# Streaming-encoder block on 8 cores: the prefix sum's outer products swap their stationary and moving operands, and the work behind them is reordered

**Profile.** How to read it: one execution, slowest core, us unless ns; L and a number is a source line. 1 busy time by engine, 2 the same in 40 slices (tenths; PEclk the granted TensorE clock), 3 DMA queues, 4 the chain that set the end, 5 groups by cost and what they waited for, 6 DMA issues and landing times.

```text
span 423.0 us, 6015 instructions; the slowest of 8 cores (419.1 to 423.0 us)
## 1 busy us (share of the span) xinstructions
PE 400.2 (95%) x2131; PEld 332.4 (79%) x2131; DVE 280.0 (66%) x564; ACT 264.7 (63%) x524; POOL 0.4 (0%) x5
## 2 busy tenths in 40 slices
PE   3699999998999999999899999999999999999993
PEld 2587787787989989878678888888888899888882
DVE  3557957479798999987767675656657564554324
ACT  4478469879888888657464956365464734543313
POOL 0000000000000000000000000000000000000000
PEclk9999999999999999999999999999999999999998
DMA  7698285059556564116616585657363576576002
GB/s 212 218 279 288 71 254 199 2 166 296 187 158 201 184 208 149 52 50 227 221 51 198 150 270 178 201 169 222 119 215 123 175 270 198 186 258 198 6 0 100
DMA packets 21454, 73.04 MB, mean 173 GB/s; under 512 B 2384, under 2 KB 2864, under 8 KB 21424
## 3 DMA queue, kind: packets, MB, share of 16 engines
q1 hardware_dynamic: 21424, 72.66, 53.0%
HBM read 71.60 MB, written 1.05 MB: 172 GB/s over the span
## 4 chain that ended last, share of the span: by engine, by line
PE 73%; DVE 9%; DMA 8%; ACT 6%; issue 2%; SPq 1%; DVEq 0%; ACTq 0%
PE bank L1671 10%; PE bank L1670 10%; PE bank L1669 10%; DMA raw<-w_in 7%; PE bank L1727 5%; PE bank L1728 5%; PE bank L1726 5%; PE bank L1462 3%; PE bank L1464 3%; PE bank L1463 3%; PE bank L1308 3%; PE bank L1306 3%; PE bank L1307 3%; DVE wl L876 2%; ACT wh L504 2%
## 5 line engine op out<-in xcount | busy, mean ns | idle before, releaser
L876 DVE SCALAR_TENSOR_TENSOR wl<-raw,gains,wh 128x512 fp32r<-128x512 f32 (+2 forms) x143 | 98.5, 746 | 33.7 <-ACT wh L504 33.7
L504 ACT ACTIVATE wh<-raw,gains 128x512 fp32r<-128x512 f32 (+2 forms) x143 | 92.0, 714 | 18.1 <-DMA raw<-w_in 8.1
L1669 PE MATMUL bank<-wh,ht_hi 128*128 128x512 f32 (+1 forms) x192 | 72.7, 379 | 0.0
L1671 PE MATMUL bank<-wl,ht_hi 128*128 128x512 f32 (+1 forms) x192 | 72.3, 376 | 0.0
L1670 PE MATMUL bank<-wh,ht_lo 128*128 128x512 f32 (+1 forms) x192 | 72.2, 376 | 0.0
L1671 PEld LDWEIGHTS bank<-wl,ht_hi 128*128 128x128 f32 x192 | 36.2, 189 | 7.0
L1669 PEld LDWEIGHTS bank<-wh,ht_hi 128*128 128x128 f32 x192 | 36.2, 189 | 6.9
L1670 PEld LDWEIGHTS bank<-wh,ht_lo 128*128 128x128 f32 x192 | 36.2, 189 | 6.9
L874 DVE TENSOR_TENSOR wl<-raw,wh 128x1024 fp32r<-128x1024 f32 x22 | 26.6, 1224 | 21.7 <-ACT wh L502 21.5
L1335 PE MATMUL bank<-wh,x_hi 128*128 128x512 f32 (+1 forms) x72 | 29.5, 409 | 10.6 <-DVE wl L876 10.6
L502 ACT ACTIVATE wh<-raw 128x1024 fp32r<-128x1024 f32 x22 | 22.8, 1058 | 22.8 <-PE bank L1728 16.0
(11 more groups left out here) (213 smaller groups left out, 749.8 us busy)
## 6 DMA issues: line engine op xcount, KB each, us to landing
raw<-w_gu SPq DMA_DIRECT2D x44, 512.0 KB, 4.8
raw<-w_down SPq DMA_DIRECT2D x22, 512.0 KB, 4.8
raw<-w_in SPq DMA_DIRECT2D x19, 512.0 KB, 7.0
raw_f<-pre_feat SPq DMA_DIRECT2D x16, 512.0 KB, 4.1
raw_t<-pre_tok SPq DMA_DIRECT2D x16, 512.0 KB, 5.1
raw<-w_out SPq DMA_DIRECT2D x8, 512.0 KB, 4.8
raw<-w_kz SPq DMA_DIRECT2D x4, 272.0 KB, 3.6
raw_f<-own_feat SPq DMA_DIRECT2D x4, 256.0 KB, 7.2
```

The source lines that it names most:

```text
L504: e = act.activation(hi[:, o:o + w], raw[n % RAW_SLOTS][:, o:o + w], ACT.Copy, scale=g)
L876: e = dve.scalar_tensor_tensor(out=lo[:, c], in0=raw[n % RAW_SLOTS][:, c], scalar=g, in1=hi[:, c].bitcast(F32), op0=ALU.mult, op1=ALU.subt ...
L1669: pe.matmul(bank[:, 0:w], hi, w_hi, start=k == 0, stop=False)
L1671: e = pe.matmul(bank[:, 0:w], hi, w_lo, start=False, stop=k == KT - 1)
```

**Starting point.**

- runs: 425.93 and 457.44 us, median 441.69 us
- the profiled execution: 424.79 us, span 423.0 us on its slowest core
- cores of that execution: 419.1 to 423.0 us, granted clock 0.991 to 0.999 of full speed (2.4 GHz)
- PE / DVE / ACT busy: 400.2 / 280.0 / 264.7 us
- prefix loop, steps with `outer`: 102.7 to 185.0 us
- behind it to OUT 4: 185.6 to 213.4 us
- from there to the end: 213.4 to 423.0 us

**Task.**

```python
k_dec = kc * jnp.exp(G_tot[:, :, None] - G)                 # keys, decayed to the end of their chunk
dS = jnp.einsum('bnthk,bnthv->nbhkv', k_dec, vc)           # per chunk: 64 keys x 128 values, 4 heads
S = a_c[..., None] * S + dS_c                               # state after each chunk
o = jnp.einsum('bnthk,nbhkv->bnthv', qc, S_all)
```

**Change tried.**

1. `outer` is turned: for each of the eight blocks of 128 features the tokens stand still and 256 decayed keys move. 12 matmuls of 512 columns become 24 of 256 columns. A now stands in banks 4 to 7 as features by keys, the form that the transposes made.
2. The 16 transposes, the copies to `a_sb` and their waits are gone. ACT and DVE split A from the banks of the sum.
3. The oldest tile is no longer part of the tile with window and meta tokens; its 32 rows stand four times, and the hi and lo parts are laid out in partition groups 0 to 95 such that one matmul over 96 rows does the three products: 8 matmuls in place of 12. DVE makes the lo parts in 32 partitions.
4. The units' order becomes OUT 0, V2 0, V2 1, OUT 1, V2 2, V2 3, OUT 2 and so on. The DMAs of the own tokens (`h`) go between OUT 5, OUT 6 and OUT 7, and wait for the end of the sum through another semaphore.
5. Behind the loop PE does OUT 0 for both tiles, the oldest tile, OUT 1 for tile 0, V2 (into one bank, each quarter as soon as its part of A is split) with the chunk products ahead of its last quarter, OUT 1 for tile 1, OUT 2 and `linear_attention` in halves, OUT 3.
6. The first chunk's state is made in one operation per head from the V2 bank and a copy of the first chunk product (`ds_0`, by ACT), so one state less is stored. DVE's split of OUT 6 moves behind the states.
7. The GLA result is scaled in the order of its banks, and its four transposes start after the first two heads.

The diff, cut to its core:

```diff
-    for k in range(2):
-        units.append((("OUT", k), D, [(0, D, k)]))
+    units.append((("OUT", 0), D, [(0, D, 0)]))
     two_k("V2")
+    units.insert(len(units) - 2, (("OUT", 1), D, [(0, D, 1)]))
...
-        sp.wait_ge(outer_mm, PRE)
-        for t in range(TILES):
-            sp.dma_start(h[t][:, :], dram["own_tok"][t]).then_inc(x_own_in, 16)
         for n in range(INDEX["OUT", 5], len(UNITS)):
             load_unit(n)
+            if n < INDEX["OUT", 5] + TILES:
+                sp.wait_ge(at_mm, 4)
+                sp.dma_start(h[n - INDEX["OUT", 5]][:, :], dram["own_tok"][n - INDEX["OUT", 5]]).then_inc(x_own_in, 16)
...
-        act.wait_ge(outer_mm, PRE)
-        for g in range(2):
-            act.activation(a_sb[:, g, 0:512], B[4 + 2 * g][:, :], ACT.Copy).then_inc(a_ev_act, 1)
         for b in range(4):
             act.wait_ge(at_mm, b + 1)
             act.activation(at_hi[:, 2 * b:2 * b + 2, :], B[4 + b][:, :].rearrange("p (k c) -> p k c", k=2),
                            ACT.Copy).then_inc(at_hi_ok, 1)
+        split(until=("OUT", 5))
+        act.wait_ge(ds_mm, 1)
+        act.activation(ds_0[:, :], B[6][:, 0:2 * DV], ACT.Copy).then_inc(ds_0_ok, 1)
         split(until=("OUT", KT - 2))
...
-        dve.wait_ge(outer_mm, PRE)
-        for g in range(2):
-            dve.tensor_copy(a_sb[:, g, 512:1024], B[5 + 2 * g][:, :]).then_inc(a_ev_dve, 1)
+        split()
         for b in range(4):
+            if b == 2:
+                split()
             dve.wait_ge(at_hi_ok, b + 1)
...
-        split(until=("OUT", KT - 2))
-        dve.wait_ge(w_used, RING_INDEX["V2", 3] + 1)
+        split(until=("OUT", KT - 3))
+        dve.wait_ge(v2_mm, 1)
+        dve.wait_ge(ds_0_ok, 1)
         for hd in range(GLA_HEADS):
...
-            e = dve.tensor_copy(state[0][rows, g, :], B[4 + g][rows, hd % 2 * DV:hd % 2 * DV + DV])
+            e = dve.scalar_tensor_tensor(out=state[0][rows, g, :], in0=B[4][rows, o:o + DV],
+                                         scalar=decay[0][rows, 2 * g:2 * g + 1], in1=ds_0[rows, DV * g:DV * g + DV],
+                                         op0=ALU.mult, op1=ALU.add)
...
+        split()
...
-            for half in range(2):
-                out = B[4 + 2 * g + half][:, :]
-                c = slice(512 * half, 512 * half + 512)
-                pe.matmul(out, kd_hi[b][rows, k], t_hi[i][rows, c], start=j == 0, stop=False)
-                pe.matmul(out, kd_hi[b][rows, k], t_lo[i][rows, c], start=False, stop=False)
-                e = pe.matmul(out, kd_lo[b][rows, k], t_hi[i][rows, c], start=False, stop=j == PRE - 1)
+            for k in range(4 * g, 4 * g + 4):
+                out, f = B[4 + k // 2][:, k % 2 * KEYW:k % 2 * KEYW + KEYW], slice(k * P, k * P + P)
+                if j == PRE - 1:
+                    e = pe.matmul(out, t_hi[i][OLD_ALL, f], kd_hi[b][OLD_ALL, :], start=False, stop=k % 2 == 1)
+                    if k % 2:
+                        e.then_inc(at_mm, 1)
+                    continue
+                pe.matmul(out, t_hi[i][:, f], kd_hi[b][:, :], start=j == 0 and k % 2 == 0, stop=False)
+                pe.matmul(out, t_hi[i][:, f], kd_lo[b][:, :], start=False, stop=False)
+                e = pe.matmul(out, t_lo[i][:, f], kd_hi[b][:, :], start=False, stop=False)
...
-        pe.wait_ge(a_ev_act, 2)
-        pe.wait_ge(a_ev_dve, 2)
-        for k in range(KT):
-            for g in range(2):
-                o = k % 2 * 256 + g * P
-                e = pe.transpose(B[4 + k // 2][:, o:o + P], a_sb[:, g, k * P:k * P + P], ident)
...
+        outer(PRE - 1, 0)
+        outer(PRE - 1, 1)
+        ready(("OUT", 1))
+        out_unit(1, 0)
...
         for k in range(KT):
             if k % 2 == 0:
+                pe.wait_ge(at_lo_ok, k // 2 + 1)
                 ready(("V2", k // 2))
+            if k == 6:
+                chunk_products()
...
+        out_unit(1, 1).then_inc(w_used, 3)
         ready(("OUT", 2))
         out_unit(2, 0)
+        pe.wait_ge(st_ok, CHUNKS // 2)
+        linear_attention(0)
         out_unit(2, 1).then_inc(w_used, 1)
-        pe.wait_ge(st_ok, CHUNKS // 2 + 1)
-        linear_attention(0)
+        pe.wait_ge(st_ok, CHUNKS)
+        linear_attention(1)
         ready(("OUT", 3))
         out_unit(3, 0)
-        pe.wait_ge(st_ok, CHUNKS + 1)
-        linear_attention(1)
-        pe.wait_ge(gla_ok, 1)
-        turn_mix(TILES, mix_gla[0], OB[0][0])
+        turn_gla(0)
         out_unit(3, 1).then_inc(w_used, 1)
```

More of the change, by code:

```diff
@@ L48 @@
 PRE = PRE_FULL + 1
-EDGE_META, EDGE_OLD = 64, 96
-OLD = slice(EDGE_OLD, P)
+EDGE_META = 64
+OLD_ROWS = 32
+OLD, OLD_LO_T, OLD_LO_K, OLD_ALL = (slice(a, b) for a, b in ((0, 32), (32, 64), (64, 96), (0, 96)))
 TAU = 16.0
@@ L233, in program @@
         at_hi, at_lo = sbuf_early("at_hi", [P, KT, KEYW], F32R), sbuf_early("at_lo", [P, KT, KEYW], F32R)
-        a_sb = sbuf_early("a_sb", [P, 2, D])
-        state = [sbuf_early(f"state{i}", [P, 2, DV]) for i in range(CHUNKS + 1)]
+        state = [sbuf_early(f"state{i}", [P, 2, DV]) for i in range(CHUNKS)]
+        ds_0 = sbuf_early("ds_0", [P, 2 * DV])
     a_hi = sbuf2("a_hi", [P, HT, OWN], F32R)
@@ L329, in x_source @@
             return dram[f"own_{which}"][pi]
-        return dram[f"pre_{which}"][PRE - 1 if pi == TILES else pi - TILES - 1]
+        return dram[f"pre_{which}"][PRE if pi == TILES else pi - TILES - 1]
     def sync(sp):
@@ L942, in log_gate @@
                 dve.wait_ge(la_ok, n + 1)
-                row = EDGE_OLD if n == NT - 1 else 0
-                carry = la[i][row:row + 1, :]
+                carry = la[i][0:1, :]
                 if n == TILES:
@@ L1198, in gla_scale @@
             dve.wait_ge(gate_silu, t + 1)
-            for hd in range(GLA_HEADS):
+            for hd in HEADS_BY_BANK:
                 c = slice(hd * DV, hd * DV + DV)
@@ L1575, in tensor @@
         out_unit(0, 0)
-        ready(("OUT", 1))
-        out_unit(1, 0)
-        outer(PRE - 1, 0)
-        outer(PRE - 1, 1)
         pe.wait_ge(dec_ok, NT)
@@ L1605, in tensor @@
                 hi, lo = at_hi[:, k, g * P:g * P + P], at_lo[:, k, g * P:g * P + P]
-                out = B[4 + g][:, 0:256]
-                pe.matmul(out, hi, w_hi, start=k == 0, stop=False)
+                out = B[4][:, 256 * g:256 * g + 256]
+                pe.matmul(out, hi, w_hi, start=k == 0 and g == 0, stop=False)
                 pe.matmul(out, lo, w_hi, start=False, stop=False)
-                e = pe.matmul(out, hi, w_lo, start=False, stop=k == KT - 1)
-            if k % 2:
+                e = pe.matmul(out, hi, w_lo, start=False, stop=k == KT - 1 and g == 1)
+            if k % 2 and k < 4:
                 e.then_inc(w_used, 1)
+        e.then_inc(v2_mm, 1)
         def linear_attention(t):
@@ L1618, in linear_attention, with turn_gla @@
                     e = pe.matmul(OB[t][hd % 2][f, o:o + DV], qg_t[t][r, hd // 2, f],
-                                  state[2 * t + half + 1][r, hd // 2, :], start=True, stop=True)
+                                  state[2 * t + half][r, hd // 2, :], start=True, stop=True)
             e.then_inc(o_mm, 1)
+        out_unit(1, 1).then_inc(w_used, 3)
         ready(("OUT", 2))
         out_unit(2, 0)
+        pe.wait_ge(st_ok, CHUNKS // 2)
+        linear_attention(0)
         out_unit(2, 1).then_inc(w_used, 1)
-        pe.wait_ge(st_ok, CHUNKS // 2 + 1)
-        linear_attention(0)
+        pe.wait_ge(st_ok, CHUNKS)
+        linear_attention(1)
         ready(("OUT", 3))
         out_unit(3, 0)
-        pe.wait_ge(st_ok, CHUNKS + 1)
-        linear_attention(1)
-        pe.wait_ge(gla_ok, 1)
-        turn_mix(TILES, mix_gla[0], OB[0][0])
+        def turn_gla(t):
+            for b in HEADS_BY_BANK:
+                if b // 2 == 0:
+                    pe.wait_ge(gla_ok, 2 * t + b % 2 + 1)
+                e = pe.transpose(OB[t][0][:, b * P:b * P + P], mix_gla[t][:, b * P:b * P + P], ident)
+            e.then_inc(mt_mm, 1)
+        turn_gla(0)
         out_unit(3, 1).then_inc(w_used, 1)
@@ L1857, in layouts @@
         edge_rope[EDGE_META:EDGE_META + META] = table[:META]
-        edge[P - OLDEST:] = prefix[:OLDEST]
+        oldest = np.zeros((OLD_ROWS, D), x.dtype)
+        oldest[OLD_ROWS - OLDEST:] = prefix[:OLDEST]
         full = np.zeros((PRE_FULL, P, D), x.dtype)
         full[:, 1:] = prefix[OLDEST:].reshape(PRE_FULL, P - 1, D)[::-1]
-        pre = np.concatenate([full, edge[None]])
+        pre = np.concatenate([full, np.tile(oldest, (P // OLD_ROWS, 1))[None], edge[None]])
         own = frames[start:start + OWN].reshape(TILES, P, D)
```

60 lines of the change are left out of this document (34 added, 26 removed).

**Effect.** Change in run time: -1.5%.

The changed kernel takes 419.53 us (mean of 7 runs), the kernel before 426.04 (7 runs); the ratio is 0.9847 [0.9824, 0.987], so 6.5 us less (5.5 to 7.5). All times here leave out the executions in which one die ran at a lower granted clock (two of nine now, one of eight before; with them the medians are 419.44 and 426.14 us). The forecast was 421.5 in 418.0 to 426.3: the sign and the range held, and the change is under 2%, as forecast, but 3.3 us were forecast to go and 6.5 went. The profiled execution took 420.39 us, with a span of 418.6 on its slowest core, core 6.

The account below looks back on a forecast made before the run. PE, busy 95% of the span, was taken to bound the kernel. From the profiled 424.79 us, +1.3 - 2.0 - 1.8 + 0.2 - 1.8 + 0.8 = -3.3 gave 421.5 us, range 418.0 to 426.3.

Parts of the forecast that it names:

- The loop, +1.3: Prefix loop: 24 turned matmuls per step at V2's pitch of 0.119 us add 0.10 per step, +1.3 us over 14 steps.
- The oldest tile, -2.0: Behind the loop: the oldest tile's 8 matmuls and borders take 1.15 us instead of 3.16, -2.0 us.
- The transposes, -1.8: Behind the loop: the transposes of A disappear from PE's work, -1.8 us.
- The border inside V2, +0.2: V2: the chunk products now stand inside it, making one more border, +0.2 us (0 to 0.4).
- The waits that go, -1.8: Behind the loop: PE's waits of 0.41 us for the states and 1.39 for the scaled GLA result go, -1.8 us.
- The waits that come, +0.8: Behind the loop: none at V2; 0.5 us for a later OUT 5 load, 0.3 for transposes, +0.8 (0 to 2.0).
- all terms at their best ends: Whole kernel: every term at its most favourable bound gives -5.8 us.
- The forecast of OUT 4: Behind the loop: OUT 4 starts about 25 us behind OUT 0 instead of 27.8.
- The pitch of kz: First rival, prefix loop: turned product costs kz's 0.1255 us pitch, +3.5 for +1.3, total 423.7; chance 0.15, shared with bad bounds.
- OUT 5's load was late: Second rival, behind the loop: the load takes 10 us, PE stands 5.3 us before GLA's first product, total 426.3; chance 0.08.
- The exposed loads: Third rival, prefix loop: weight loads do not hide, pitch 0.188 us, +21.7 for +1.3, total 441.9; chance 0.06.
- The fourth: Fourth rival, whole kernel: over 2% faster, needing 8.5 us off; chance 0.04.

**Why the prediction was right, and where it was not.**

- **What bounds it, held.** PE is full in the loop before and after, and what changed in PE's work behind it came out in full: the oldest tile's form moved first h by 1.78 us.
- **The loop, +1.3: mis-sized.** Measured +0.18. The step that failed is the choice of V2's 0.119 as nearest row for its shape. The pitch was 0.114 in most steps and 0.118 in some; the lower bound, half of the 512-column pitch, was nearer. The argument for the load beside the matmul held, but without a floor. With 128 columns the chosen rows would have given about half of what was measured.
- **The oldest tile, -2.0.** Measured -2.2 (0.94 for 3.16): 0.118 a matmul with both borders in it, where 0.20 was taken for borders; on cores whose clock fell behind the old form 1.5 us more. **The transposes, -1.8**, are gone as forecast; what they cost was not measured alone. **The border inside V2, +0.2**: from the last OUT matmul ahead of V2 and chunk products to the first behind them are 7.70 us (190.45 to 198.15), before 7.73; so 0.
- **The waits that go, -1.8.** From OUT 0 to first h a core without a new wait takes 30.76 us, core 5 before 36.73: -5.97, of which -2.2, -1.8 and 0 are above. That leaves -1.9 for the waits; no run brings them back one by one.
- **The waits that come, +0.8.** There is none ahead of V2, and none anywhere on four of eight cores; three lose 0.5 to 1.6 at the states and one 0.8 around the transposes, 0.5 in the mean. The mechanism, OUT 5's late load with the own tokens' load behind it, was named, and the runs with that load moved away showed it. As one figure for all cores it was too large.
- **The sum.** With what was measured it is +0.2 - 2.2 - 1.8 + 0 - 1.9, so -5.7 on a core without a new wait, and -5.2 with the mean of the new waits; the runs gave -6.5 (5.5 to 7.5). Of the 3.2 us that the forecast missed, 1.1 are the loop, 0.3 the new waits and 0.5 the small terms (oldest tile, border, old waits); that leaves 1.3. The clock behind the oldest tile had no term at all, as it was read on core 5 alone. An estimate of it: cores 2 and 4 of before have a mean clock of 0.992 and 0.991, the others 0.995 or more; in the 34 executions of before that were timed beside the experiments, 88 of 272 cores have 0.993 or less, with the change 3 of 104 in 13. With 1.5 us taken off these cores the slowest core would be 0.5 us earlier before and 0.1 now, so 0.4 of the 1.3; the other 0.9 is within the interval.
- **What was luck.** The change took off 6.5 us, more than the 5.8 of all terms at their best ends. The forecast of 421.5 came out only 2.0 above the result since it was made against one execution that lay 1.25 below the later mean; the two errors partly cancelled. The forecast of OUT 4 at about 25 us behind OUT 0 was a slip: the prediction's own terms behind OUT 0 add up to -4.6, which is 23.2. It came at 21.8 to 23.5.
- **The rivals.** The pitch of kz came nowhere. OUT 5's load was late by 2 us on some cores, not by 6. The exposed loads did not come: the pitch is 0.114 to 0.118, under 0.13. That rival was right in that the load counts, and wrong on its price: the 0.188 of the earlier trace rows is a length that overlaps, as the floor of 0.112 beside loads of the same length shows. The fourth did not come.

**What to carry to other kernels.**

Halving the columns of the matmuls and doubling their number was almost free here at 256 columns; at 128 the loop took 117.8 us for 82.9: find the pitch of the shortest full-width matmuls in the trace, and keep the columns above it. Price a block of matmuls by the distance between starts in its own loop, not by another stage's row of the same shape. A load that nobody needs soon can make the one issued just ahead of it late; where a chain hangs on that one, issue the other later, or move the chain's work ahead of the wait. Read the granted clock on every core and not on the slowest one alone: here that one showed 1.00 in a stretch that cost two other cores 1.5 us.

**What was not expected of the hardware.**

- The full-width matmuls of these products, with a load each, stand no closer than 0.111 to 0.112 us at 128 moving columns, whichever operand stands, where 256 take 0.113 to 0.120; transposes of 128 columns stand 0.109 apart.
- The record of a weight load is 0.19 us long in all of these (189 ns mean over 112 loads below, from the groups by line of the changed kernel), while a new one starts every 0.114:

```profile
L1484 PEld LDWEIGHTS bank<-kd_hi,x_lo 128*128 128x128 f32 x112 | 21.1, 189 | 0.0
```

- Eight matmuls of 96 rows between others of 128 cost 0.94 us, 0.118 each with both borders in it; twelve of 32 rows before cost 3.16, where twelve pitches of 0.230 are 2.76. In or right behind the matmuls on 32 rows the clock fell to 1.2 GHz on two of eight cores (three and eight in the runs with 256 and 128 columns), though PE did not stand; with 96 or 128 rows on none, in eleven traces.
- In the same kernel some steps run at a pitch of 0.114 and some at 0.118, with the granted clock at 1.00 in both. What decides it was not found.
